# The first projection stage of a hybrid backbone step: other order of column chunks, and steps of GLA, attention and convolution placed by tables

## The edit

The column chunks of the first projection come in another order: queries, the low-rank input of the decay and keys of GLA first, then the convolution's gate and value, GLA's values and gate, and the rest as before. The decay `z` runs at piece 5 in place of 17, on three banks of PSUM, and ScalarE adds its bias. The other steps are placed by tables, each engine with its own. ScalarE takes over several copies and all of GLA's silu. The taps are issued by tables up to the eleventh attention unit; the convolution's mean and variance come at pieces 53 and 55 in place of 43 and 45, and its normalisation after the last unit. Both final states of GLA are computed in one step. The core of the diff, in which lines that only wait, allocate or declare signals are mostly left out:

```diff
@@ -58,10 +58,11 @@
 
 
 RAW, SPL = 2, 4
-IN_CHUNKS = ([(C_CG, 256), (C_CA, 256), (C_CG + 256, 256), (C_CA + 256, 256), (C_GG, 256), (C_GG + 256, 256),
-              (C_LR, 2 * RANK), (C_GQ, 256), (C_GK, 256), (C_GV, 256), (C_GV + 256, 256),
+IN_CHUNKS = ([(C_GQ, 256), (C_LR, 2 * RANK), (C_GK, 256), (C_CG, 256), (C_CG + 256, 256), (C_CA, 256), (C_CA + 256, 256),
+              (C_GV, 256), (C_GV + 256, 256), (C_GG, 256), (C_GG + 256, 256),
               (C_DQ, 256), (C_DQ + 256, 256), (C_DK, 256), (C_DK + 256, 256), (C_DV, 256), (C_DV + 256, 256)]
              + [(C_GATE + 256 * i, 256) for i in range(12)])
+K_GQ, K_LR, K_GK, K_CG, K_CA, K_GV, K_GG, K_DQ, K_DV, K_GATE = 0, 1, 2, 3, 5, 7, 9, 11, 15, 17
 N_IN = 2 * len(IN_CHUNKS)
 N_BR = 12
...
 N_FO = KH
+
+PAIR_OF = [c % 2 for c in range(27)] + [0, 0]
+MEAN_AFTER, VAR_AFTER = 53, 55
+
+SCORE_AT = [34, 35, 37, 39, 40, 42, 44, 45, 47, 49, 51, 53, 55, 57]
+SCORES = {p: u for u, p in enumerate(SCORE_AT)}
+HEAD_SUM_AT = [41, 46, 52]
+
+LEVEL_AT = [10, 12, 14, 16, 17, 20, 21, 23, 26]
+CACHE_KEYS_AT = 21
+ROTATE_AT = [24, 26, 28, 31]
+PROMPT_KEYS_AT = 33
+GLA_OUT_AT = [29, 30, 31, 32]
+GLA_SUM_AT = [29, 30, 31, 33]
+STATE_AT = 34
+
+EXP_AT = [12, 14, 15, 17, 19, 21, 23, 25, 27]
+CACHE_KEYS_ACT = 26
+SQUARE_ACT = [33, 34, 35, 36]
+RSTD_ACT = [34, 35, 36, 37]
+PROMPT_KEYS_ACT = 37
+STATE_ACT = 39
+GLA_HI_ACT = 42
+SCORE_ACT = [38, 39, 41, 43, 44, 46, 48, 49, 51, 53, 54, 57, 59, 61]
+
+LEVEL_TAPS = [0, 6, 8, 8, 7, 8, 7]
+STATE_TAPS = 9
+OUT_TAPS = [0, 6, 5, 2]
+MAX_TAPS = [2, 2, 2, 2, 2, 2, 1, 2, 0, 2, 2, 2]
+WEIGHT_TAPS = [2, 6, 6, 0, 5, 3, 2, 6, 6, 2, 6, 6]
...
@@ TensorE, in front of each piece s of the first projection
                     if l and s == 3:
                         mod_mm(l, 2, KD - 1)
-                    if s <= 6:
-                        for k in ((0, 1) if s == 0 else (s + 1,)):
-                            mod_mm(l, 3, k)
-                    if 7 <= s <= 13:
-                        for k in ((0, 1) if s == 7 else (s - 6,)):
-                            mod_mm(l, 4, k)
-                    if s == 8:
-                        mod_turn(l, 2)
-                    if s == 10:
-                        mod_turn(l, 3)
-                    if s == 15:
-                        mod_turn(l, 4)
-
+                    if s in (9, 15, 21):
+                        mod_turn(l, {9: 2, 15: 3, 21: 4}[s])
+                    for vec, first in ((3, 10), (4, 16)):
+                        if first <= s < first + 4:
+                            if s == first:
+                                pe.wait_ge(mod_out.sem, vec_at[l, vec])
+                            mod_mm(l, vec, 2 * (s - first))
+                            mod_mm(l, vec, 2 * (s - first) + 1)
+                    if s == 5:
+                        pe.wait_ge(*evacuated(l, K_LR))
+                        pe.wait_ge(*wa_in.at(l, 32))
+                        for i in range(4):
+                            for tt in range(NT):
+                                ins = mm(ps[:, 4 + tt, P * i:P * i + P], m["wa"][:, i // 2, P * (i % 2):P * (i % 2) + P],
+                                         m["lrT"][:, tt * P:tt * P + P], start=True, stop=True)
+                        ins.then_inc(z_done.sem, 1)
+                    if s == 7:
+                        level(-1)
+                    if s in LEVEL_AT[:LEVELS]:
+                        level(LEVEL_AT.index(s))
+                    if s in LEVEL_AT[LEVELS:]:
+                        whole(LEVEL_AT.index(s) - LEVELS)
+                    if s == CACHE_KEYS_AT:
                         pe.wait_ge(*ctx_in.at(l, 64))
+                        pe.wait_ge(mod_out.sem, vec_at[l, 4] + 1)
                         for hh in range(H):
-                            ins = nc.tensor.transpose(ps[:, 6, P * hh:P * hh + P], m["ck_rows"][:, P * hh:P * hh + P],
+                            ins = nc.tensor.transpose(ps[:, 7, P * hh:P * hh + P], m["ck_rows"][:, P * hh:P * hh + P],
                                                       ident[:])
                         ins.then_inc(keys_t.sem, 1)
-                    if s == 17:
-
-                        pe.wait_ge(*pair_read[0].at(l, 4))
-                        pe.wait_ge(*wa_in.at(l, 32))
-                        pe.wait_ge(*small_v.at(l, 3))
-                        pe.wait_ge(mod_out.sem, vec_at[l, 4] + 1)
-                        for i in range(4):
-                            ins = mm(ps[:, 4 + i, 0:T], m["wa"][:, i // 2, P * (i % 2):P * (i % 2) + P], m["lrT"][:],
-                                     start=True, stop=True)
-                        ins.then_inc(z_done.sem, 1)
-                    if s == 19:
-                        level(-1)
-                    if s in range(21, 21 + 2 * LEVELS, 2):
-                        level((s - 21) // 2)
-                    if s in (35, 37):
-                        whole((s - 35) // 2)
-                    if s in (28, 30, 32, 34):
-                        rotate((s - 28) // 2)
-                    if s == 36:
+                    if s in ROTATE_AT:
+                        rotate(ROTATE_AT.index(s))
+                    if s == PROMPT_KEYS_AT:
                         prompt_keys()
-                    if s in (38, 40):
-                        state((s - 38) // 2)
-                    if 39 <= s < 43:
-                        gla_out(s - 39)
-                    if 40 <= s < 44:
-                        head_square_sum(s - 40)
-                    if s == 43:
+                    if s == STATE_AT:
+                        state()
+                    if s in GLA_OUT_AT:
+                        gla_out(GLA_OUT_AT.index(s))
+                    if s in GLA_SUM_AT:
+                        head_square_sum(GLA_SUM_AT.index(s))
+                    if s == MEAN_AFTER:
                         conv_mean()
-                    if s == 45:
+                    if s == VAR_AFTER:
                         conv_var()
-                    if s in (50, 53, 56):
-                        head_square_sum(H + (s - 50) // 3)
-                    if 46 <= s:
-                        values(s - 46)
-                    if 45 <= s < 57:
-                        weights_T(s - 45)
-                    if 44 <= s < 56:
-                        scores(s - 44)
+                    if s in HEAD_SUM_AT:
+                        head_square_sum(H + HEAD_SUM_AT.index(s))
+                    if s in SCORES:
+                        u = SCORES[s]
+                        if u >= 2:
+                            values(u - 2)
+                        if 1 <= u <= 12:
+                            weights_T(u - 1)
+                        if u < 12:
+                            scores(u)
...
@@ ScalarE, evacuate(c)
+                    if c == K_GQ:
+                        fn(m["gqk"][:, 0, :, :], src, ACT.Copy, scale=DK ** -0.5).then_inc(done, 1)
+                    elif c == K_LR:
+                        act.wait_ge(*h_lo_ready.at(l, 2 * KD))
+                        fn(m["lrT"][:], src[0:2 * RANK, 0, :], ACT.Copy).then_inc(done, 1)
+                    elif c == K_GK:
+                        fn(m["gqk"][:, 1, :, :], src, ACT.Copy).then_inc(done, 1)
+                    elif c in (K_CG, K_CG + 1):
+                        fn(m["sq" if c == K_CG else "cg2"][:], src, ACT.Sigmoid).then_inc(done, 1)
...
@@ ScalarE, in front of each piece s (it runs about four pieces ahead)
-                    high(s)
-                    if (s - 5) % 2 == 0 and 0 <= (s - 5) // 2 < len(IN_CHUNKS):
+                    if s == 7:
+                        evacuate(K_LR)
+                    if s != 9:
+                        high(s)
+                    if (s - 5) % 2 == 0 and 0 <= (s - 5) // 2 < len(IN_CHUNKS) and s != 7:
                         evacuate((s - 5) // 2)
-                    if s == 18:
+                    if s == 9:
+                        f0 = m["fac0"][:].rearrange("p a b c d -> p (a b c d)")
+                        act.wait_ge(*z_done.at(l, 1))
+                        for i in range(4):
+                            fn(m["fac0"][:, i // 2, i % 2, :, :], ps[:, 4:7, P * i:P * i + P], ACT.Abs,
+                               bias=m["prm"][:, R_BA + i:R_BA + i + 1]).then_inc(za.sem, 1)
+                        for i in range(4):
+                            fn(m["fac1"][:, i // 2, i % 2, :, :], ps[:, 4:7, P * i:P * i + P], ACT.Identity,
+                               bias=m["prm"][:, R_BA + i:R_BA + i + 1]).then_inc(zb.sem, 1)
+                        act.wait_ge(*za.at(l, 4))
+                        fn(f0, f0, ACT.Exp, scale=-1.0).then_inc(za.sem, 1)
+                        act.wait_ge(*za.at(l, 5))
+                        fn(f0, f0, ACT.Ln, bias=m["one"][:]).then_inc(za.sem, 1)
+                        high(s)
+                    if s in (11, 17, 23):
+                        mod_take(l, {11: 2, 17: 3, 23: 4}[s])
+                    if s in (13, 19, 25):
+                        mod_put(l, {13: 2, 19: 3, 25: 4}[s])
```

(188 more changed lines are left out.)

235 lines of the change are left out of this document (118 added, 117 removed).

## The computation

```python
h = rmsnorm(x, norm1_g) * (1 + sc1) + sh1
gq, gk, gv, gg, glr, cu, dq, dk, dv, gates = split(h @ w_in)       # 1024 -> 7200 columns
log_a = log_sigmoid(glr @ w_a2 + b_a) / 16                         # decay, forward and backward
o_f, o_b = gla_chunk_scan(gq, gk, gv, log_a), the same on flipped  # 4 heads, 64 x 128
o_gla  = rmsnorm(o_f + o_b, gla_norm_g) * silu(gg)
y      = a * sigmoid(gate)                                         # a, gate = split(cu), 512 channels
o_conv = silu(layernorm(conv1d_depthwise(y, conv_w, width 31) + conv_b))
dq, dk = rotary(dq), rotary(dk)                                    # latent tokens alone
w      = softmax(q1 k1) - lam * softmax(q2 k2)                     # 4 heads, cached keys for latents
o_diff = rmsnorm(w @ v, diff_subln_g) * (1 - lam_init)
merged = sigmoid(ga) * (o_gla @ wb1) + sigmoid(gb) * (o_conv @ wb2) + sigmoid(gc) * (o_diff @ wb3)
x = x + g1 * (merged @ w_out);   then a SwiGLU feed-forward with its own norm
```

## Where the time went without the edit

| what | value |
|---|---|
| time, median of 3 runs | 1645.58 us (1644.45 to 1649.77) |
| the profiled execution's own time, and its span | 1645.08 us, 1643.1 us |
| TensorE matmul busy | 1490.1 us (91%) |
| TensorE weight load busy | 1371.3 us (83%) |
| VectorE busy | 756.4 us (46%) |
| ScalarE busy | 577.7 us (35%) |
| GpSimd busy | 746.4 us (45%) |
| mean granted clock of TensorE | 0.961 |

### Profiler output for the unedited kernel

One profiled execution on the slowest core, in us unless ns is written; L12 is line 12 of the kernel. 1 busy time (PEld: TensorE's weight loads), 2 busy tenths in 40 slices (PEclk: granted clock), 3 DMA queues, 4 the chain that ended last, 5 costly groups with the idle time before them and its releaser, 6 DMA issues.

```text
span 1643.1 us, 22476 instructions
## 1 busy us (share of the span) xinstructions
PE 1490.1 (91%) x9085; PEld 1371.3 (83%) x9085; DVE 756.4 (46%) x1048; ACT 577.7 (35%) x763; POOL 746.4 (45%) x292
## 2 busy tenths in 40 slices
PE   5799778989998999999989979789899899999998
PEld 2688778878898799999968768778789879999997
DVE  2349999244474412210041889962445641212002
ACT  2322332344553433333232233223446243333321
POOL 1343474323345355555534445533334535555551
PEclk8899899999999999999989989999999999999999
DMA  8853222322254355553337422232222533343431
GB/s 315 282 196 90 78 73 75 94 74 65 90 180 128 126 175 187 167 200 128 122 105 252 133 78 77 77 90 71 65 77 90 205 103 120 125 128 128 124 122 63
DMA packets 161262, 208.65 MB, mean 127 GB/s; under 512 B 9228, under 2 KB 135176, under 8 KB 161160
## 3 DMA queue, kind: packets, MB, share of 16 engines
q1 hardware_dynamic: 161160, 207.22, 39.2%
HBM read 204.05 MB, written 3.15 MB: 126 GB/s over the span
## 4 chain that ended last, share of the span: by engine, by line
PE 61%; DVE 25%; ACT 5%; DMA 4%; issue 3%; POOL 1%; SPq 0%; DVEq 0%; ACTq 0%; POOLq 0%
PE ps L596 18%; PE ps L598 17%; PE ps L597 17%; DVE conv_acc L1389 9%; PE ps L548 2%; DVE fac L1518 2%; DMA w_raw<-in_w_out_dram 2%; PE ps L563 2%; POOL w_lo L519 1%; DVE attn L1532 1%; DVE t L1353 1%; DVE fac L1495 1%; DVE prefix L1469 1%; ACT w_hi L1056 1%; DVE mx L1621 1%
## 5 line engine op out<-in xcount | busy, mean ns | idle before, releaser
L519 POOL TENSOR_TENSOR w_lo<-w_raw,w_hi 128x1024 fp32r<-128x1024 f32 x288 | 746.2, 2594 | 867.9 <-ACT w_hi L1056 674.9
L596 PE MATMUL ps<-h_hi,w_hi 128*128 128x384 f32 x1600 | 561.1, 351 | 30.4 <-DVE h_lo L1359 18.7
L597 PE MATMUL ps<-h_lo,w_hi 128*128 128x384 f32 x1600 | 543.6, 340 | 0.0
L598 PE MATMUL ps<-h_hi,w_lo 128*128 128x384 f32 x1600 | 543.5, 340 | 0.0
L1056 ACT ACTIVATE w_hi<-w_raw 128x1024 fp32r<-128x1024 f32 x200 | 211.0, 1057 | 494.5 <-PE ps L598 395.2
L596 PEld LDWEIGHTS ps<-h_hi,w_hi 128*128 128x128 f32 x1600 | 307.3, 192 | 61.3 <-issue 29.4
L597 PEld LDWEIGHTS ps<-h_lo,w_hi 128*128 128x128 f32 x1600 | 307.5, 192 | 1.8
L598 PEld LDWEIGHTS ps<-h_hi,w_lo 128*128 128x128 f32 x1600 | 306.7, 192 | 0.0
L1270 ACT ACTIVATE w_hi<-w_raw 128x1024 fp32r<-128x1024 f32 x88 | 93.4, 1061 | 244.7 <-PE ps L598 228.1
L1389 DVE SCALAR_TENSOR_TENSOR conv_acc<-conv_in,cw,conv_acc 128x399 f32<-128x399 f32 x240 | 177.1, 813 | 0.1
L1676 DVE TENSOR_TENSOR sq<-sq,ps 128x768 f32<-128x768 f32 x22 | 21.0, 954 | 273.3 <-PE ps L598 273.3
(11 more groups left out here) (226 smaller groups left out, 1729.3 us busy)
## 6 DMA issues: line engine op xcount, KB each, us to landing
w_raw<-in_w_in_dram SPq DMA_DIRECT2D x112, 512.0 KB, 3.6
w_raw<-in_w_ffn_in_dram SPq DMA_DIRECT2D x88, 512.0 KB, 3.5
mod_late<-in_w_mod_dram SPq DMA_DIRECT2D x64, 512.0 KB, 5.7
w_raw<-in_w_ffn_out_dram SPq DMA_DIRECT2D x44, 512.0 KB, 3.7
mod_early<-in_w_mod_dram SPq DMA_DIRECT2D x32, 512.0 KB, 5.2
w_raw<-in_w_branch_dram SPq DMA_DIRECT2D x24, 512.0 KB, 3.4
w_raw<-in_w_out_dram SPq DMA_DIRECT2D x16, 512.0 KB, 3.4
out_dram<-stage SPq DMA_DIRECT2D x6, 256.0 KB, 2.3
```

The costliest lines, as they stand in the source:

```text
L519: nc.gpsimd.tensor_tensor(m["w_lo"][:, j], m["w_raw"][:, j % RAW], m["w_hi"][:, j].bitcast(F32), ALU.subtract).then_inc(lo_ready.sem, 1)
L596: mm(out, hi[:, at:at + P], rhs[0][:, k, :], start=start, stop=False)
L597: mm(out, hi[:, at:at + P], rhs[1][:, k, :], start=False, stop=False)
L598: ins = mm(out, lo[:, at:at + P], rhs[0][:, k, :], start=False, stop=stop)
```

## On the chip

New time over old: 0.9536, so faster.

The changed kernel takes 1570.45 us (median, 1568.44 to 1572.74) against 1646.64 us for the kernel before in the same comparison: ratio 0.9536, 95% interval 0.9515 to 0.9558, 76.2 us less. The profiled execution's span went from 1643.1 to 1570.9 us.

The account below looks back on a forecast made before the run. TensorE, busy for 91% of the span, was taken as the bound, held up by VectorE in the first projection stage. Per layer 27 + 3.5 - 3 + 4 = 31.5 us, about 63 together, gave 1582 us, range 1552 to 1618.

Parts of the forecast that it names:

- The main cause: First projection stage: VectorE holds TensorE up; TensorE loses 11.4, 8.1 and 5.9 us in three 30 us slices.
- the early decay and the spread taps: Decay starts with the first three column chunks; 120 taps, 87.5 us of VectorE, spread from decay to eleventh attention unit.
- the scan of the decay would run before any tap: Decay in the first projection stage: started with the first three column chunks, its scan runs before any tap is due.
- Rotation and level waits, with their smaller kin: Each layer: of 23.8 us of rotation and level waits, with some 8 us of smaller ones, 27 us go.
- Attention: Attention units, spaced wider: 3.5 us given back in each layer.
- The convolution's end: End of the convolution: new waits there cost 3 us in each layer.
- The clock: Each layer gains 4 us, since 18.6 us of work at 0.77 would be 14.3 at full clock.
- no matrix work goes away: TensorE, whole kernel: the change removes no matrix work; time can come only from gaps and stretches at lowered clock.
- some waits would stay: VectorE stays nearly full while levels and ropes run, so some waits remain; no size given.
- The rival: TensorE stands at mean, variance and first levels 35 us more in each layer, ending at 1652 us; slower given 0.08.

## Afterwards

### Why the prediction was right, and which of its terms were not

**The main cause was named, and it carries about half of the gain.** The prediction's reason was that VectorE, working through the taps (the multiply-add instructions of the convolution) in its own order, held TensorE up. Taps cut to 16 of 399 columns, with their number and order kept, took 76 us from the kernel before (1570.58 us in place of 1646.51) and 39 us from the changed one (1531.52 in place of 1570.45). So 37 of the 76.2 us are taps that no longer cost time. The place of the taps is what does it: in the changed kernel, with nothing altered but their place (all 124 among the levels, none beside the attention), the time was 1633.05 us, 62.6 us more, and TensorE's waits behind the levels grew from 15.5 to 77.1 us. The other 39 us are there with short taps too: between the two kernels with short taps the waits for the attention weights (11.0 us) and for the modulation's weights (8.4 us) went, and TensorE's busy time fell by 16.7 us. Which steps of the reordering bring them was not taken apart.

**Spreading needs room behind the levels.** The prediction took the early decay and the spread taps as one. In the old order, with the 56 taps ahead of the decay taken from there and the last 54 put behind the levels, the kernel took 1684.11 us, since 54 taps in a row took 33.8 us and TensorE stood for 29.8 us in the first layer and 25.0 us in the second. That the scan of the decay would run before any tap was right: it starts at 87.0 us, in place of 167.6 before, and the first tap of the changed kernel at 128.4 us. The levels start earlier with it: the first masked copy of a level begins at 112.0 us in place of 188.6. By the program the taps can run beside the attention because the convolution's mean, which needs them all, now comes at piece 53 and not at 43. No run moves the mean in the old order, so how the gain divides between the early decay and the later mean is not shown; nor was the work that ScalarE took over tried by itself.

**The terms of the sum.** The prediction forecast 1582 us with a gain of 63 us, and 1570.45 us lies within its range of 1552 to 1618. Its total of idle time was close, 55 us forecast and 54.7 us measured, but partly by errors that cancel:

- Rotation and level waits, with their smaller kin: 27 us in a layer were to go. By the waits of the first layer they went from 12.4 + 11.4 + 3.8 + 3.7 + 1.2 = 32.5 us to 4.4 + 3.4 + 1.9 = 9.7 us, so 22.8 us. Oversized by 4 us in a layer.
- Attention: 3.5 us in a layer were to come back. Waits for `prob` and `rstd` fell from 7.7 to 4.9 us, 2.8 us, and 1.7 us for squares of GLA's heads are new.
- The convolution's end: 3 us of new waits in a layer were charged, and there are none. TensorE's wait for the squares in the variance is 2.1 us in a layer before and after.
- The head of the stage: the prediction looked at 110 to 500 us and missed the waits for the modulation's weights ahead of it, 9.1 us in both layers. With those vectors alone multiplied two pieces later, the kernel before took 1632.70 us, 13.8 us less. This is the step that was absent; what it is worth inside the changed kernel was not run by itself.
- The clock: 4 us in a layer, 8 in all. Its size came out, its working did not. The traces show two levels of the granted clock, 1.0 and 0.5. Added up over the clock records of the traces, TensorE was busy at the lower level for 84.7 us before and 68.7 us after; the 16.0 us less are worth at most 8 us. But the prediction took all 18.6 us of work in the stretch of 170 to 200 us as done at its mean clock of 0.77, 4.3 us too long. In the kernel before, the lower level of that stretch lay around TensorE's longest wait, with only 4.7 us of work in it, worth about 2.4 us:

```profile
175.50:189.00 13.50, 4.73 (x31) 4.51 (x32) 13.40 (x16) 5.75 (x7) 6.18 (x2) 0.51 0.23 66
```

- Busy time at the same clock: the prediction had no term for it, as "no matrix work goes away". It fell by some 9.4 us. With the work at the lower level counted at half, TensorE was busy for 1447.7 us before and 1438.3 us after. The same sum is 1448.2 and 1440.0 us with short taps in either kernel, and 1438.9 us with all taps among the levels, so it goes with the new order of the steps and not with the taps. Part of it lies in small matmuls, such as those of the two final states, now in one step (4.1 to 2.1 us). Which steps bring the rest stays open.

The profiled spans differ by 72.2 us, 9 us more than the 63 us forecast, and this missing term is as large as that. That the idle time came out so close is in part luck: the head of the stage, absent, and the charge for the convolution's end, not needed, make up for terms that were too large.

**VectorE remains a limit.** That some waits would stay was right, and 39 us of the time still hang on the taps: with short taps the changed kernel took 1531.52 us. The tables hide about half of what the taps had cost, 76 us before and 39 us after.

**The rival did not occur.** A stop at the mean and the variance, with 35 us more in each layer, was the way to 1652 us. The first layer's last tap starts at 368.0 us, the mean is taken off from 382.0 us on, and TensorE's waits name no tap. VectorE itself waits for 14.4 us at the normalisation, for ScalarE's root, and TensorE, busy for 12.9 of the 15 us from 384 to 399 us, has branch pieces to work on in that time.

### What to carry to other kernels

Where an in-order engine that is busy for only 46% of the span still holds up the one that counts, look at its order in the stages where it is full: filler work there (here the taps) should stand at the places that have slack, and these may have to be made first by moving its consumer later. Making the filler cheap in the old and in the new kernel, with every instruction and wait left in place, tells in two runs what it costs in each and what the rest of a change is worth by itself. Look at the waits just ahead of the stage too. Take what the clock costs from the work that is done at the lower level, not from the mean of a stretch, which counts idle time as well, and not from the length of the waits: with all taps among the levels TensorE idled for 58.4 us more than in the changed kernel and was busy for 0.8 us more, while with two modulation vectors multiplied later in the kernel before it idled for 6.0 us less and was busy for 6.7 us less.

### What the runs showed of the hardware

In the changed kernel the same tap took from 0.62 to 2.8 us, with a median of 0.63 us. 23 of its 240 taps took more than 0.9 us, and each of them overlaps an instruction of GpSimd's `w_lo`. So do other instructions of VectorE with two operands in SBUF, as a short one in the changed kernel's timeline shows (start, duration), beside GpSimd's:

```profile
299.33 2.52 DVE L1719 SCALAR_TENSOR_TENSOR prob<-prob,mx 128x128 f32<-128x128 f32 x1
```

```profile
299.37 2.34 POOL L566 TENSOR_TENSOR w_lo<-w_raw,w_hi 128x1024 fp32r<-128x1024 f32 x1 [4.53 <-ACT w_hi L1103]
```

In the kernel before, the eight instructions of this shape took 0.35 us on average. VectorE's instruction ended at 301.85 us and GpSimd's at 301.71, and TensorE's wait for the attention weights ended with it:

```profile
301.91 0.48 PE L871 MATMUL ps<-ident,prob 128*128 128x128 f32 x1 [4.38 <-DVE prob L1719]
```

The Trainium skill, page "SBUF — State Buffer", section "Who interferes with whom", says that a VectorE instruction with two SBUF inputs contends with a GpSimd instruction that reads SBUF; the trace agrees, with 2.52 us for an instruction of 128 columns.

It goes the other way too. With all taps among the levels, 21 of them run in one block up to 220.68 us, and GpSimd, which started near its end and went on beside the decay's factors, took 9.01 us for two pieces, where one takes 2.34 us in the row above:

```profile
209.14 11.54 DVE L1492 SCALAR_TENSOR_TENSOR conv_acc<-conv_in,cw,conv_acc 128x399 f32<-128x399 f32 x21
```

```profile
218.58 9.01 POOL L566 TENSOR_TENSOR w_lo<-w_raw,w_hi 128x1024 fp32r<-128x1024 f32 x2 [21.80 <-ACT w_hi L1103]
```

The taps of this block started 0.55 us apart (11.54 / 21), although GpSimd's first instruction was under way in the last 2.1 us of it. The longest such case is in the second layer of the kernel with its early taps moved, where one piece of GpSimd's work, started beside the block of 54 taps, took 23.0 us, where the median is 2.4 us:

```profile
1110.18 22.97 POOL L519 TENSOR_TENSOR w_lo<-w_raw,w_hi 128x1024 fp32r<-128x1024 f32 x1 [10.13 <-ACT w_hi L1056]
```

So a long block of taps is cheap for VectorE and dear for GpSimd. The mean of a tap over the whole kernel was 0.71 us with all taps among the levels and 0.72 us with the early taps moved, against 0.81 us in the kernel before and 0.83 us in the changed one. The taps took 151.0, 153.6, 177.1 and 185.2 us in all, GpSimd's `w_lo` 747.9, 764.7, 746.2 and 711.2 us. The fastest of the four kernels pays the most for its taps.

After a long wait TensorE comes back at its lower clock. With the taps in the levels it stood for 15.4 us and then ran like this (TensorE's timeline):

```profile
208.54 2.93 PE L741 MATMUL ps<-fac 64*128 64x128 f32 x24 [15.43 <-DVE attn L1612]
211.40 1.11 PE L937 MATMUL ps<-ident,ck_rows 128*128 128x128 f32 x4
212.17 0.67 PE L643 MATMUL ps<-h_hi,w_hi 128*128 128x384 f32 x1
212.63 0.52 PE L644 MATMUL ps<-h_lo,w_hi 128*128 128x384 f32 x1
```

These matmuls last 0.52 us, against 0.33 us a little later, and the granted clock from 200 to 230 us was 0.67. The lower level is 1.2 GHz, the upper 2.4 GHz. In the changed kernel the clock's part, at most 8 us of busy time, came on top of the 54.7 us of idle time that went.
